# Decay rows from one bf16 product of three parts, and a decay matrix with minus one on its diagonal

## The chip, the cores and the metric

The kernel runs on one core of one Trainium2 chip. The metric is the device time of one execution in microseconds, the median of several runs. "PE" is TensorE, "DVE" VectorE, "ACT" ScalarE, "POOL" GpSimd, "SP" SyncE.

## The reference

Two encoder layers over 512 tokens of width 1024. Each layer projects the input, runs a gated delta rule in both directions (8 heads of width 128) beside a windowed attention, merges the two branches, normalizes, and ends in a gated feed-forward part. The change touches only the delta rule. What it computes per chunk, cut to what matters:

```
g = jnp.cumsum(chunks(g), axis=-1)
decay = jnp.exp(jnp.where(lower_incl, g[..., :, None] - g[..., None, :], -jnp.inf))
kk = jnp.einsum("bhnid,bhnjd->bhnij", k, k)
lmat = jnp.where(strict, beta[..., :, None] * kk * decay, 0.0) + eye
t_inv = lax.linalg.triangular_solve(lmat, eye, left_side=True, lower=True, unit_diagonal=True)
u = t_inv @ (v * beta);  w = t_inv @ (k * beta * exp(g));  qk = (q @ k.T) * decay
```

`g` is a small log decay per token, head and direction. The decay matrix needs, for each head and direction, the running sum of `g` laid out along a row and repeated in all partitions (the "decay row"), and the running sum as a column.

## The kernel before, in words

The kernel takes chunks of 128 tokens, so four chunks (`CHUNKS`), and does all four of a head at once in tiles of 128 x 512. Everything is written out by hand: each engine has its own program, and semaphores order them. There is no scheduler; an engine works its queue in the order of the code.

One layer runs through these stages on PE. First the **convolution stage**: 24 units (12 pairs, q, k and v of 8 heads) of 24 products of 128 x 512 each. A unit's result goes from PSUM bank 0 or 1 to ACT (`conv_centre`, L1118), then four dependent steps on DVE (`conv_pair`, L1518), then ACT again (`conv_activate`, L1122), and PE turns it (`qkv_turn`, L634). PE may start a unit only when DVE has done the convolution two units back (`qkv_unit` waits on `conv_step`). Between the pairs lie small jobs: `decay_inputs`, `decay_rates` and `decay_tables` on DVE work out the decays, PE sums them (`decay_sums`, L658, a wait on DVE's last step L1433), and after pair 9 DVE runs `key_scales` (L1464, L1465) and `front_scale` (L1471, L1475) for the first head: a copy of the head's table, and the scaled q (`qn`) and k (`kn`). PE turns these two after pair 10 (`front_turn`, L697), just ahead of unit (11, 0).

Then the **head stage**, eight heads. In each, PE inverts the unit lower triangular matrix in six levels (L762, L773, L778, L781), then forms a residual (L787 to L793), corrects the inverse (L806), and scans the four chunks in both directions (`step` 0 to 3: L837, L849, L855, L828, L821). Pieces of other projections (`fill`, L528 to L530) are set between as cover. The next head's preparation is woven in: `front_turn` behind the residual, `front_rows` for direction 0 at the end of step 0 and for direction 1 in step 1, `front_products` in step 2, `front_back` at the end.

`front_rows` (L706, L708) makes the decay row of one direction in a PSUM bank: for each chunk one f32 product of the head's log decay, a column read with step zero so that it stands in all 128 columns, with a triangular matrix; then one bf16 product that adds a large negative number above or below the diagonal. ACT takes the exponential (`front_decays`, L1147, L1149).

The residual takes, for each direction, one f16 product of 512 columns with minus two on the diagonal (L787), and for each chunk a product of the unit matrix with itself (L791) and two with the matrix `NA`, in two parts (L792, L793). `NA` has plus one on its diagonal: DVE writes it there (L1487).

POOL splits each weight tile of the stream, once it has landed, into two parts: `wh` (L489) and `wl` (L492).

## Time and profile before

| what | value |
|---|---|
| median of 3 runs | 2559.76 us (2557.21 to 2561.8) |
| the profiled execution's own time | 2559.85 us |
| its span in the profile | 2557.9 us |
| mean granted clock of TensorE | 0.985 |
| PE busy | 2411.8 us, 94% |
| PEld (weight load) busy | 1992.5 us, 78% |
| DVE busy | 1139.2 us, 45% |
| ACT busy | 785.6 us, 31% |
| POOL busy | 1134.8 us, 44% |

The span runs from the first to the last recorded instruction. A matmul's duration is its latency: matmuls overlap, so what one costs PE is the distance between two starts, not its duration. An f32 product leaves two records. In the rows, "x4" is a merged run of four records, and what stands in brackets is the idle time of the engine ahead of it and what ended it.

### The profile page before, as it was taken

Reading aid. Unit: us, or ns where it says so; the run is one execution under the profiler, and the core shown is the slowest. Engines: PE = TensorE matmul, PEld = TensorE weight load, DVE = VectorE, ACT = ScalarE, POOL = GpSimd, SP = SyncE. Lnnn points to the kernel's source line nnn. Section 1 sums busy time; section 2 is a strip of 40 time slices with the busy share of each in tenths; the row PEclk is TensorE's granted clock in tenths of the full one; section 3 lists DMA queues with packets and bytes.
Section 4 is the critical chain, followed back from the end, with each engine's and each line's share of the span. In section 5 each row is a group of like instructions: output and inputs, shape, how many; then the busy total and the mean of one; then the engine's idle time right before and its main releaser. Section 6 shows DMA issues by size and latency. Waiting matters only on the chain.

```text
span 2557.9 us, 35595 instructions
## 1 busy us (share of the span) xinstructions
PE 2411.8 (94%) x14240; PEld 1992.5 (78%) x14240; DVE 1139.2 (45%) x2035; ACT 785.6 (31%) x2112; POOL 1134.8 (44%) x674
## 2 busy tenths in 40 slices
PE   8999999998999999999999999999899998999997
PEld 6877877777888778888778778778688876788885
DVE  4667677653334341110256666776533446311103
ACT  3544443463422121110045444444634221111100
POOL 4543322333324556666545432332232246566665
PEclk9999999999999999999999999999999999999999
DMA  3221111111113323332222111111111133233332
GB/s 131 83 75 42 38 42 42 50 39 34 50 40 108 106 73 95 98 99 91 93 99 83 58 43 37 54 43 38 46 34 42 47 111 107 83 99 97 109 99 82
DMA packets 53251, 181.68 MB, mean 71 GB/s; under 512 B 7392, under 2 KB 8032, under 8 KB 53088
## 3 DMA queue, kind: packets, MB, share of 16 engines
q1 hardware_dynamic: 44496, 160.71, 19.9%
q10 hardware_dynamic: 8592, 18.69, 2.3%
q8 instruction: 114, 1.87, 0.3%
q14 instruction: 49, 0.40, 0.0%
HBM read 169.94 MB, written 4.19 MB: 68 GB/s over the span
## 4 chain that ended last, share of the span: by engine, by line
PE 79%; DVE 11%; ACT 4%; issue 3%; DMA 1%; POOL 1%; ACTq 0%; DVEq 0%; SPq 0%; POOLq 0%
PE PS L528 20%; PE PS L530 20%; PE PS L529 20%; DVE Y L1617 3%; PE PS L888 3%; PE PS L944 3%; PE PS L930 1%; DMA w_raw<-stream 1%; PE PS L762 1%; PE PS L849 1%; ACT DT L1149 1%; PE PS L706 1%; PE PS L773 1%; DVE V L1605 1%; PE PS L837 1%
## 5 line engine op out<-in xcount | busy, mean ns | idle before, releaser
L489 POOL TENSOR_SCALAR wh<-w_raw 128x1024 fp32r<-128x1024 f32 (+1 forms) x301 | 324.4, 1078 | 1316.2 <-DMA w_raw<-stream 1315.7
L492 POOL TENSOR_TENSOR wl<-w_raw,wh 128x1024 fp32r<-128x1024 f32 (+1 forms) x301 | 721.5, 2397 | 25.1
L528 PE MATMUL PS<-xh,wh 128*128 128x512 f32 x1664 | 688.1, 414 | 23.2 <-POOL wl L492 7.2
L530 PE MATMUL PS<-xl,wh 128*128 128x512 f32 x1664 | 657.5, 395 | 0.0
L529 PE MATMUL PS<-xh,wl 128*128 128x512 f32 x1664 | 656.0, 394 | 0.0
L528 PEld LDWEIGHTS PS<-xh,wh 128*128 128x128 f32 x1664 | 318.1, 191 | 82.8 <-POOL wl L492 8.5
L530 PEld LDWEIGHTS PS<-xl,wh 128*128 128x128 f32 x1664 | 316.6, 190 | 68.8
L529 PEld LDWEIGHTS PS<-xh,wl 128*128 128x128 f32 x1664 | 318.7, 192 | 54.5
L1518 DVE SCALAR_TENSOR_TENSOR conv_acc<-PS,cw,conv_acc 128x510 f32<-128x510 f32 x192 | 143.9, 749 | 122.0 <-ACT conv_acc L1118 116.8
L1865 DVE TENSOR_TENSOR hf<-sg,PS 128x512 f32<-128x512 f32 x44 | 30.3, 688 | 358.6 <-PE PS L530 358.6
L528 PE MATMUL PS<-wh,hh 128*128 128x512 f32 x352 | 139.6, 396 | 3.2 <-POOL wl L492 3.2
L529 PE MATMUL PS<-wh,hl 128*128 128x512 f32 x352 | 139.4, 396 | 0.0
L530 PE MATMUL PS<-wl,hh 128*128 128x512 f32 x352 | 139.4, 396 | 0.0
L1756 DVE SCALAR_TENSOR_TENSOR x<-x,PS 128x1024 f32<-128x1024 f32 x12 | 14.6, 1220 | 278.5 <-PE PS L530 278.5
L1605 DVE TENSOR_TENSOR V<-PS,lev_mask 128x512 f16<-128x512 f32 x192 | 123.6, 686 | 13.1 <-PE PS L762 10.3
L1195 ACT CAST X<-PS 128x512 f16<-128x512 f32 x128 | 73.5, 585 | 132.3 <-PE PS L781 126.1
L1352 ACT ACTIVATE hh<-hf 128x512 fp32r<-128x512 f32 x44 | 27.8, 633 | 252.9 <-DVE hf L1865 252.9
L1617 DVE TENSOR_TENSOR Y<-PS,Y 128x512 f16<-128x512 f32 x128 | 85.5, 689 | 27.0 <-PE PS L773 26.9
L1683 DVE TENSOR_REDUCE att<-PS 128x4 f32<-128x1024 f32 (+1 forms) x32 | 47.7, 1490 | 102.4 <-PE PS L893 80.3
L1337 ACT ACTIVATE ln_rs<-ln_rs 128x1 f32<-128x1 f32 x16 | 3.2, 203 | 292.7 <-DVE ln_rs L1779 292.7
L773 PE MATMUL PS<-V,X 128*128 128x128 f16 x768 | 76.0, 222 | 15.1 <-DVE V L1605 5.8
L1275 ACT ACTIVATE pr<-PS,att 128x256 f32<-128x256 f32 (+1 forms) x128 | 65.8, 528 | 74.0 <-DVE att L1686 73.9
(249 smaller groups left out, 4064.7 us busy)
## 6 DMA issues: line engine op xcount, KB each, us to landing
w_raw<-stream SPq DMA_DIRECT2D x300, 512.0 KB, 3.5
x<-x_in ACTq DMA_DIRECT2D x6, 512.0 KB, 7.0
qx<-qx ACTq DMA_DIRECT2D x48, 64.0 KB, 2.0
raw<-raw ACTq DMA_DIRECT2D x32, 64.0 KB, 2.1
ln_g<-ln_rows ACTq DMA_DIRECT2D x4, 512.0 KB, 4.3
ln_b<-ln_rows ACTq DMA_DIRECT2D x4, 512.0 KB, 5.4
x_park<-x ACTq DMA_DIRECT2D x4, 512.0 KB, 4.9
x<-x_park ACTq DMA_DIRECT2D x4, 512.0 KB, 6.4
```

The costliest lines, as they stand in the source:

```text
L489: nc.gpsimd.tensor_scalar(wh[s][:, w], w_raw[s][:, w], 1.0, 1.0, ALU.mult, ALU.mult).then_inc(w_hi_done, 1)
L492: nc.gpsimd.tensor_tensor(wl[s][:, w], w_raw[s][:, w], wh[s][:, w].bitcast(F32), ALU.subtract).then_inc(split_done, 1)
L528: mm(o, ah, bh, start=first, stop=False)
L529: mm(o, al, bh, start=False, stop=False)
L530: return mm(o, ah, bl, start=False, stop=last)
L773: ins = mm(PS[:, 3 * r + 1, c * P:(c + 1) * P], X[r][:, c, :], V[r][:, c, :], start=True, stop=True)
L888: ins = mm(PS[:, j, q * P:(q + 1) * P], qx[:, g // 2 * GQ + q, b * P:(b + 1) * P], kz[:, g, (lo + j) * P:(lo + j + 1) * P], start=q == 0, ...
L944: ins = mm(PS[:, 7, q * HD:(q + 1) * HD], pT[:, j, q * P:(q + 1) * P], v_tok[:, lo + j, g * HD:(g + 1) * HD], start=j == 0, stop=j == hi - ...
L1195: copy(X[r][:].rearrange("p c t -> p (c t)"), PS[:, 3 * r + 2, :]).then_inc(x_upd[r], 1)
L1518: STT(conv_acc[s][:, lo:hi], PS[:, s, lo + d:hi + d], w, conv_acc[s][:, lo:hi], ALU.mult, ALU.add).then_inc(conv_step, 1)
L1605: TT(V[r][:], bank(3 * r), rows(y_mask[r][lev]), ALU.mult).then_inc(v_ready[r], 1)
L1617: TT(Y[r][:], bank(3 * r + 1), Y[r][:], ALU.add).then_inc(y_upd[r], 1)
```

## The change

The decay row now comes from sums that are already made. DVE writes the negated running sums, three times side by side, into `cum_cols` (in `decay_tables`, from PSUM; before, it wrote the plain decays into the table as `T_G`). PE turns them once a layer (`turn_sums`, four products, behind unit (8, 0)), so that 96 partitions hold three copies (32 partitions each, 16 of them in use, one for each head and direction) of the sums along 512 tokens. DVE splits them in six operations (`split_sums`, behind pair 9) into three bf16 parts, one for each 32 partitions of `cum_rows`. `front_rows` is then one bf16 product: a column of `pick` with ones at the three rows that belong to the head and direction, read with step zero, against `cum_rows`. The product that adds the mask stays.

The decay matrix `NA` now has minus one on its diagonal (`minus_id`, and the first level's mask is minus one there), so that its product with `Y` already holds one of the two `-Y` that the residual needs: the product with minus two goes, and the unit matrix is added in one product of 512 columns instead of four of 128.

```diff
@@ front_rows (TensorE)
-                    pe.wait_ge(head_cols, m + 1)
-                    for c in range(CHUNKS):
-                        mm(PS[:, 4 + r, c * P:(c + 1) * P], ht[m % 2][:, T_G, r, c:c + 1].broadcast_to([P, P]), tri[r],
-                           start=c == 0, stop=False, skip_group_check=True)
+                    pe.wait_ge(cum_split, (l + 1) * 6)
+                    n = r * HEADS + m % HEADS
+                    mm(PS[:, 4 + r, :], pick[0:96, n:n + 1].broadcast_to([96, P]), cum_rows[0:96, :],
+                       start=True, stop=False, skip_group_check=True)
@@ once a layer (TensorE, behind unit (8, 0))
+                def turn_sums():
+
+                    pe.wait_ge(gate_dve, l * 19 + 11)
+                    for c in range(CHUNKS):
+                        ins = nc.tensor.transpose(PS[0:96, 5, c * P:(c + 1) * P], cum_cols[:, c, :], ident)
+                    ins.then_inc(cum_turned, 1)
@@ residual (TensorE)
-                        mm(PS[:, 3 * r, :], minus_two[:], Y[r][:].rearrange("p c t -> p (c t)"), start=True,
+                        mm(PS[:, 3 * r, :].rearrange("p (c t) -> p c t", c=CHUNKS), id_16[:], rows(id_16[:]), start=True,
                            stop=False, skip_group_check=True)
                         for c in range(CHUNKS):
                             o = PS[:, 3 * r, c * P:(c + 1) * P]
-                            mm(o, id_16[:], id_16[:], start=False, stop=False, skip_group_check=True)
@@ start (VectorE)
-            TS(minus_two[:], ident, -2.0, None, ALU.mult).then_inc(ready_bf, 1)
+            TS(minus_id[:], ident, -1.0, None, ALU.mult).then_inc(ready_bf, 1)
+            nc.vector.tensor_reduce(pick[:], ident.rearrange("p (w n) -> p n w", w=4)[:, 0:2 * HEADS, :],
+                                    mybir.AxisListType.X, ALU.max).then_inc(ready_bf, 1)
@@ decay_rates (VectorE)
+                    nc.vector.memset(cum_cols[:], 0.0).then_inc(cum_zero, 1)
@@ decay_tables (VectorE)
-                        ins = TS(tab[:, :, T_G, r, :].rearrange("p h c -> p c h"), sm[8][:, :, r * 8:(r + 1) * 8], -1.0,
-                                 None, ALU.mult)
+                        sums_of = PS[:, 4, r * 32:(r + 1) * 32].rearrange("p (c h) -> p c h", c=CHUNKS).unsqueeze(1)
+                        ins = TS(cum_cols[:].rearrange("p c (w n) -> p w c n", w=3)[:, :, :, r * 8:(r + 1) * 8],
+                                 sums_of.broadcast_to([P, 3, CHUNKS, HEADS]), -1.0, None, ALU.mult)
@@ new, once a layer (VectorE, behind pair 9, ahead of key_scales)
+                def split_sums():
+
+                    whole = PS[0:96, 5, :]
+                    top, mid = cum_rows[0:96, :], cum_mid[0:96, :]
+                    rest = cum_rest[0:96, :]
+                    dve.wait_ge(cum_turned, l + 1)
+                    nc.vector.tensor_copy(top, whole).then_inc(cum_split, 1)
+                    dve.wait_ge(cum_split, l * 6 + 1)
+                    TT(rest, whole, top, ALU.subtract).then_inc(cum_split, 1)
+                    dve.wait_ge(cum_split, l * 6 + 2)
+                    nc.vector.tensor_copy(mid, rest).then_inc(cum_split, 1)
+                    dve.wait_ge(cum_split, l * 6 + 3)
+                    TT(rest, rest, mid, ALU.subtract).then_inc(cum_split, 1)
+                    nc.vector.tensor_copy(cum_rows[32:64, :], cum_mid[32:64, :]).then_inc(cum_split, 1)
+                    dve.wait_ge(cum_split, l * 6 + 5)
+                    nc.vector.tensor_copy(cum_rows[64:96, :], cum_rest[64:96, :]).then_inc(cum_split, 1)
@@ front_nat (VectorE)
-                    nc.vector.copy_predicated(NAT[r][:], rows(ident.bitcast(I32)), rows(ident)).then_inc(nat_done, 1)
+                    nc.vector.copy_predicated(NAT[r][:], rows(ident.bitcast(I32)),
+                                             rows(minus_id[:])).then_inc(nat_done, 1)
@@ constants
-    lows[0] = lows[0] | (i[:, None] == i[None, :])
+    lows[0] = lows[0].astype(np.float32) - np.eye(P)
```

The head's table also loses its sixth part, so that the copy L1471 moves 40 numbers instead of 48.

On TensorE, at the end of step 0 of the second head's scan (`ht` is the head's table, `cst` the triangular matrix, `neg_bf` the mask, `S` the state), before:

```order
L849 MATMUL PS<-VS1_150,kn0_113 128x128 [waits vs_ready1]
L706 MATMUL PS<-cst_62,ht1_156 128x128 [waits head_cols,kT_ready,qT_ready]
L706 MATMUL PS<-cst_62,ht1_156 128x128 x3
L708 MATMUL PS<-neg_bf0_74,id_bf_71 128x512
L828 MATMUL PS<-S00_141,kT0_117 128x128 [waits s_ready0]
```

and now, at the same place of a head's scan:

```order
L865 MATMUL PS<-VS1_155,kn0_118 128x128 [waits vs_ready1]
L721 MATMUL PS<-cum_rows_75,pick_74 128x512 [waits cum_split,kT_ready,qT_ready]
L723 MATMUL PS<-neg_bf0_76,id_bf_71 128x512
L844 MATMUL PS<-S00_146,kT0_122 128x128 [waits s_ready0]
L844 MATMUL PS<-S10_148,kT0_122 128x128 [waits s_ready1]
```

Four f32 products of 128 columns became one bf16 product of 512 columns, and the wait on `head_cols` became one on `cum_split`. The work ahead of them (L849, now L865) and behind them (L828, now L844) stands where it stood.

On VectorE, between the convolutions of pair 9 and pair 10 (`rn` are the norms, `raw` the projected q and k, `tab` the table), before:

```order
L1518 SCALAR_TENSOR_TENSOR conv_acc1_93<-PS,cw_76,conv_acc1_93 128x510 [waits conv_step]
L1464 RECIPROCAL rn_84<-rn_84 128x64 [waits gate_act]
L1465 TENSOR_SCALAR rn_84<-rn_84 128x32 [waits gate_dve]
L1471 COPY ht0_155<-tab_83 128x48 [waits gate_dve]
L1475 TENSOR_TENSOR qn_112<-raw_90,rn_84 128x512
L1475 TENSOR_TENSOR kn0_113<-raw_90,rn_84 128x512
L1518 SCALAR_TENSOR_TENSOR conv_acc0_92<-PS,cw_76,conv_acc0_92 128x510 [waits conv_centred]
```

and now:

```order
L1480 CAST cum_rows_75<-PS 96x512 [waits cum_turned]
L1482 TENSOR_TENSOR cum_rest_104<-PS,cum_rows_75 96x512 [waits cum_split]
L1484 CAST cum_mid_105<-cum_rest_104 96x512 [waits cum_split]
L1486 TENSOR_TENSOR cum_rest_104<-cum_rest_104,cum_mid_105 96x512 [waits cum_split]
L1487 COPY cum_rows_75<-cum_mid_105 32x512
L1489 CAST cum_rows_75<-cum_rest_104 32x512 [waits cum_split]
L1502 RECIPROCAL rn_86<-rn_86 128x64 [waits gate_act]
L1503 TENSOR_SCALAR rn_86<-rn_86 128x32 [waits gate_dve]
L1509 COPY ht0_160<-tab_85 128x40 [waits gate_dve]
L1513 TENSOR_TENSOR qn_117<-raw_92,rn_86 128x512
L1513 TENSOR_TENSOR kn0_118<-raw_92,rn_86 128x512
L1557 SCALAR_TENSOR_TENSOR conv_acc0_94<-PS,cw_78,conv_acc0_94 128x510 [waits conv_centred]
```

Six operations stand ahead of the reciprocal, each but one with a wait on the one before it; all that follows in DVE's queue, the convolution of pair 10 among it, stands behind them.

## Rows read from the trace of the kernel before

**Rows 1.** The page: busy time of the engines, and the chain that ended last.
```profile
PE 2411.8 (94%) x14240; PEld 1992.5 (78%) x14240; DVE 1139.2 (45%) x2035; ACT 785.6 (31%) x2112; POOL 1134.8 (44%) x674
...
PE 79%; DVE 11%; ACT 4%; issue 3%; DMA 1%; POOL 1%; ACTq 0%; DVEq 0%; SPq 0%; POOLq 0%
```

**Rows 2.** Instruction groups by form, TensorE: busy us, mean ns, idle before.
```profile
L706 PE MATMUL PS<-cst,ht 128*128 128x128 f32 x256 | 33.8, 275 | 0.0
...
L791 PE MATMUL PS<-id 128*128 128x128 f16 x128 | 23.1, 220 | 0.0
```

**Rows 3.** Timeline, head 0, first steps of the scan: start, duration, engine, line.
```profile
213.94 0.52 DVE L1655 COPY S<-PS 128x128 f32<-128x128 f32 x2 [2.48 <-PE PS L849]
213.96 1.06 PE L706 MATMUL PS<-cst,ht 128*128 128x128 f32 x8
...
214.85 0.38 PE L708 MATMUL PS<-neg_bf,id_bf 128*128 128x512 bf16 x1
...
215.07 0.61 PE L828 MATMUL PS<-S,kT 128*128 128x128 f32 x4
...
217.19 0.37 ACT L1226 ACTIVATE VS<-PS,bdl 128x128 f32<-128x128 f32 x1
...
218.28 0.61 PE L849 MATMUL PS<-VS,kn 128*128 128x128 f32 x4
```

**Rows 4.** Timeline of TensorE, residual of head 0.
```profile
204.93 0.39 PE L787 MATMUL PS<-Y,minus_two 128*128 128x512 f16 x1
...
205.82 0.38 PE L787 MATMUL PS<-Y,minus_two 128*128 128x512 f16 x1
```

**Rows 5.** Timeline of TensorE between convolution units 10 and 11, layer 0.
```profile
158.26 0.60 PE L697 MATMUL PS<-cst,kn 128*128 128x128 f32 x4
158.62 0.48 PE L528 MATMUL PS<-xh,wh 128*128 128x512 f32 x1
```

**Rows 6.** Waits of TensorE: us in total, times, longest.
```profile
PE PS L697 <- DVE kn L1475: 4.9, 3, 1.8
```

**Rows 7.** Timeline of VectorE around its block for pair 9, layer 0.
```profile
146.50 3.10 DVE L1518 SCALAR_TENSOR_TENSOR conv_acc<-PS,cw,conv_acc 128x510 f32<-128x510 f32 x4 [2.74 <-ACT conv_acc L1118]
151.87 0.55 DVE L1464 RECIPROCAL rn<-rn 128x64 f32<-128x64 f32 x1 [2.27 <-ACT rn L1112]
152.45 0.60 DVE L1465 TENSOR_SCALAR rn<-rn 128x32 f32<-128x32 f32 x1
...
153.79 0.69 DVE L1475 TENSOR_TENSOR kn<-raw,rn 128x512 f32<-128x512 f32 x1
154.40 3.10 DVE L1518 SCALAR_TENSOR_TENSOR conv_acc<-PS,cw,conv_acc 128x510 f32<-128x510 f32 x4
```

**Rows 8.** Timeline of GpSimd in the same stretch.
```profile
149.49 1.05 POOL L489 TENSOR_SCALAR wh<-w_raw 128x1024 fp32r<-128x1024 f32 x1 [2.40 <-DMA w_raw<-stream]
150.62 2.40 POOL L492 TENSOR_TENSOR wl<-w_raw,wh 128x1024 fp32r<-128x1024 f32 x1
155.39 1.05 POOL L489 TENSOR_SCALAR wh<-w_raw 128x1024 fp32r<-128x1024 f32 x1 [2.37 <-DMA w_raw<-stream]
156.52 2.39 POOL L492 TENSOR_TENSOR wl<-w_raw,wh 128x1024 fp32r<-128x1024 f32 x1
```

**Rows 9.** Instruction groups by form, VectorE.
```profile
L1722 DVE COPY pT<-PS 128x512 f32<-128x512 f32 x48 | 31.4, 682 | 0.2 <-PE PS L930 0.2
...
L1379 DVE CAST id_bf<-cst 128x128 bf16<-128x128 f32 x1 | 1.0, 984 | 0.0
```

**Rows 10.** Busy time by stretch; TensorE's granted clock stands after the engines.
```profile
103.70:107.00 3.30, 3.30 (x9) 2.55 (x9) 2.00 (x3) 2.28 (x3) 3.06 (x2) 0.50 0.00 0
456.00:460.00 4.00, 3.98 (x26) 3.17 (x27) 1.98 (x3) 1.01 (x2) 2.58 (x2) 1.00 0.00 0
```

**Rows 11.** Timelines of TensorE: two starts after a wait.
```profile
102.50 0.63 PE L658 MATMUL PS<-sm,cst 128*128 128x32 f32 x4 [1.84 <-DVE sm L1433]
...
456.02 0.65 PE L697 MATMUL PS<-cst,kn 128*128 128x128 f32 x4 [1.59 <-DVE kn L1475]
```

More of the change, by code:

```diff
@@ L110 @@
         ISSUED[_h, _s] = STEPS[_n][0]
-T_G, T_NEG_CUM, T_EG, T_NEG_EG, T_BETA, T_NEG_BETA = range(6)
+T_NEG_CUM, T_EG, T_NEG_EG, T_BETA, T_NEG_BETA = range(5)
 SMALL = 8
@@ L152, in trunk @@
         id_16 = place("id_16", [P, P], F16)
-        minus_two = place("minus_two", [P, P], F16)
+        minus_id = place("minus_id", [P, P], F32)
+        pick = place("pick", [P, 2 * HEADS], BF16)
+        cum_rows = place("cum_rows", [P, SEQ], BF16)
         neg_bf = [place(f"neg_bf{r}", [P, P], BF16) for r in range(2)]
@@ L162, in trunk @@
         neg_snk = place("neg_snk", [P, DEPTH * 16], F32)
-        tab = place("tab", [P, HEADS, 6, 2, CHUNKS], F32)
+        tab = place("tab", [P, HEADS, 5, 2, CHUNKS], F32)
         rn = place("rn", [P, 2 * HEADS, CHUNKS], F32)
@@ L182, in trunk @@
         ba = place("ba", [P, CHUNKS, 32], F32, big + 83 * KB)
+        cum_cols = place("cum_cols", [P, CHUNKS, 3 * 32], F32, big + 94 * KB)
+        cum_rest = place("cum_rest", [P, SEQ], F32, big + 96 * KB)
+        cum_mid = place("cum_mid", [P, SEQ], BF16, big + 98 * KB)
         baT = place("baT", [32, SEQ], F32, big + 87 * KB)
@@ L220, in trunk @@
         OT = [head_buf(f"OT{r}", [P, P]) for r in range(2)]
-        ht = [head_buf(f"ht{s}", [P, 6, 2, CHUNKS]) for s in range(2)]
+        ht = [head_buf(f"ht{s}", [P, 5, 2, CHUNKS]) for s in range(2)]
         egl = [[head_buf(f"egl{s}{r}", [P, CHUNKS]) for r in range(2)] for s in range(2)]
@@ L731, in _ @@
                             decay_sums()
+                        if i == 8 and s == 0:
+                            turn_sums()
                         if i == U_QKV // 2 - 1 and s == 0:
@@ L1537, in _ @@
                     if i == 9:
+                        split_sums()
                         key_scales()
```

10 lines of the change are left out of this document (7 added, 3 removed).

## The prediction

> **What bounds the kernel now.** I read the page first. PE is busy 94% of the span, the chain that ended last is 79% PE, and no other engine is busy over 45% [rows 1]. So a product taken off PE is time gained, unless PE comes sooner to something that is not ready. Then the groups by form, for what goes [rows 2], and timelines for its pace, since durations overlap [rows 3, 4]. Then the waits of PE, for what is already late [rows 6]. Last, the place where the new VectorE work is put, on PE, DVE and POOL together [rows 5, 7, 8].
>
> **What goes from PE.** In front_rows the four f32 products start at 213.96 and the mask product at 214.85, so they take 0.89 us; the mask product, bf16 with 512 columns, takes from 214.85 to 215.07, 0.22 us [rows 3]. The new product has the same form as the mask product, so I price it at 0.22 and its gain at 0.67. There are 256 records of L706 [rows 2], two for each product, four products each time: 32 times. 32 x 0.67 = 21.4 us. A stationary operand in bf16 read with step zero is not in the trace. From below it costs nothing beyond the 0.22; from above it is what the f32 ones cost, 0.22 each and 0.89 for four, and then nothing is gained. The f32 column has step zero too and shows no idle [rows 2], so I take 0.22.
>
> The residual of one direction takes 0.89 us, from 204.93 to 205.82, for one product of 512 columns and twelve of 128 [rows 4]. Take 0.22 for the first, and the twelve cost (0.89 - 0.22) / 12 = 0.056 each. Afterwards one of 512 and eight of 128 are left: 0.22 + 0.45 = 0.67, a gain of 0.22. L791 has 128 products, four for each of 32 residuals [rows 2]: 32 x 0.22 = 7.1 us. Together 28.5 us.
>
> **What comes on PE.** turn_sums is four f32 products of the turning kind, twice. Four of them take PE from 158.26 to 158.62 in one place, and the row's own 0.60 is latency [rows 5]; I take 0.44 at the most, so 0.9 us for both layers. 27.6 is left.
>
> **Where PE comes too soon in the heads.** (1) Direction 0's front_rows was the cover for the copies of the state. Their run ends at 214.46, and the second product of L828 that reads the last of them starts 0.22 after the first, at 215.29 before and 214.62 now: 0.16 to spare, no wait. (2) Direction 1's covered the last VS, ready at 217.56. L849 starts at 218.28, and its second product 0.22 later: 217.83 now, 0.27 to spare [both rows 3]. (3) The residual covers the scaled k that front_turn reads. In three of the 14 heads with a next one PE already waits for it, 4.9 us in all [rows 6]; there, DVE's kn hangs on nothing that moves, so the 0.44 gained on both directions goes into a longer wait: 1.3 us. In some other heads kn is late though PE does not yet wait; I put as much on them, between 0 and 3 us. 2.6 us lost, 25.0 left.
>
> **The new VectorE chain.** This is where the sum turns. Behind the convolution of pair 9 (from 146.50, 3.10 long, to 149.60) DVE stood idle for 2.27 us until ACT's root arrived at 151.87, and then needed until 154.40 for key_scales and front_scale [rows 7]. The six operations of split_sums fall in that hole, but do not fit. The first two read PSUM: 0.68 like the copy L1722 [rows 9], and about 0.7, which with two semaphore steps ends near 151.05. The next reads and writes SBUF only, and POOL's wl runs from 150.62 to 153.02 [rows 8]. What such a clash does stands in the trace: L1465, 32 columns, began at 152.45 and ended at 153.05, with wl's end, while the reciprocal ahead of it ran on [rows 7, 8]. And the cast L1379, 128 columns SBUF to SBUF, took 0.98 where the 512 from PSUM take 0.68 [rows 9]. So the third operation ends at about 153.4, the fourth (0.69) at 154.1, the last two at about 154.7 (0.2 to 0.4 each), the reciprocal at 155.3. Now POOL's next pair is there, wh from 155.39 to 156.44 and wl from 156.52 to 158.91 [rows 8]. L1465, the table copy, qn and kn all work in SBUF. At most two or three of them slip in between the two; kn comes behind wl whichever way it falls, and ends near 160.1 instead of 154.40, which is 5.7 late.
>
> What waits behind it: the convolution of unit (10, 0), 3.10 long, ends at 163.2 instead of 157.50. PE's unit (11, 0) waits for exactly that, and would start at 158.62 [rows 5]. So 1.1 us of slack are used up and PE stands for 4.6 us, in each layer: 9.2. The two layers run the same code in the same order. All that comes later (unit (11, 1), the first head's front) hangs on unit (11, 0) and moves with it. Bounds: if the third operation were not held, kn would end near 157.5 (3.1 late, 2.0 lost a layer); if one more pair of POOL came between, it would be held until about 164.8 (some 10 us late, 9 lost).
>
> The Trainium skill ("SBUF - State Buffer", section "SBUF: two separate sides") says that VectorE and GpSimd share a pair of ports by an exclusive lock, which a VectorE operation takes when it has two SBUF inputs, or one and runs in a two-port mode. By it the two-input subtraction is held whatever the cast does; if the cast is not in such a mode, the case of 3.1 us follows. For the one-input L1465 the trace agrees: 0.60 us with wl running [rows 7, 8].
>
> **The clock.** After a wait of 1.84 us (L658) the granted clock was 0.50 from 103.70 to 107.00; after one of 1.59 us (L697) it was 1.00 [rows 10, 11]. A stand of 4.6 us is far beyond the first. 3.3 us at half speed give away 1.65; in each layer: 3.3 us.
>
> **Free edits.** The memset in decay_rates (384 columns, about 0.4) stands ahead of the chain on which L658 waits 1.84 us [rows 11]. Its first operation is one of those that POOL holds, so most of the 0.4 falls into a hold: I take 0, bound 0 to 0.9 a layer. The start (a reduction and a negation, some 0.4 us) lies in DVE's idle time ahead of the first convolution. The 40-wide table copy and PSUM as the source of decay_tables gain nothing PE waits for. The changed diagonal costs nothing.
>
> **Sum.** -28.5 + 0.9 + 2.6 + 9.2 + 3.3 = -12.5 us. The profiled execution took 2559.85 (1.95 around its span of 2557.9), equal to the median of 2559.76 within 0.1: **2547.3 us**.
>
> **Rivals.**
> - *The split hides, or nearly.* The third operation is not held and the chain catches up: 2.0 lost a layer, perhaps a half-speed stretch: 27.6 - 2.6 - 4.0 = 21.0, so 2539, down to 2535 when nothing is lost. For it: DVE's hole of 2.27 us. Against: L1465's hold. Chance 0.27.
> - *One more pair of POOL in the way*, or the longer waits for kn now pass the point between 1.59 and 1.84 us where the clock falls. The former costs 4.5 more a layer, the latter three times 1.65. 2552 to 2556. Against the former: with PE standing, POOL gets no new tile. Chance 0.14.
> - *The pick product costs what it replaces* (rows of 96 partitions, step zero): 21.4 gone, 2569, **slower**. It decides from 0.61 us a product: 32 x (0.61 - 0.22) is the 12.5 gained. Against it: L706 reads with step zero at full pace. Chance 0.03.
> - *The heads' cover is really thinner*: waits at L828 and L849 take 0.3 to 0.5 of each 0.67: 2555 to 2560. Against: 0.16 and 0.27 to spare in head 0. Chance 0.06.
>
> **How the numbers follow.** The forecast holds 0.50 (its own range 2543 to 2551). 0.2% is 5.1 us, about what this measurement can tell from nothing: faster means under 2554.6. Faster: 0.50 + 0.27 + 0.10 = 0.87. Same: 0.04 of the second rival and 0.05 of the last: 0.09. Slower: 0.03 of the third and 0.01 of the last: 0.04. The range reaches into the first two rivals: 2535 to 2554.
>
> **What would show it.** 32 records of the pick product, 0.22 us ahead of the mask's; 0.67 us for a residual; DVE's third split operation ending with POOL's wl; kn ending about 5.7 us later against pair 9's convolution; an idle time of 4 to 5 us ahead of unit (11, 0) in both layers, and 0.50 granted behind it; L697's waits at 6.2 us or more. It is wrong if unit (11, 0) starts without a wait, or if L844 or L865 show one in step 0 or 1.

## The result: 6 us instead of 12.5, and the profile after

| | kernel before | changed kernel |
|---|---|---|
| median of 20 runs each, in turn on one chip | 2563.3 us | 2558.17 us (2549.38 to 2569.37) |
| ratio, 95% interval | | 0.9977 (0.9968 to 0.9987) |
| profiled execution, its span | 2559.85, 2557.9 us | 2558.27, 2556.5 us |
| mean granted clock, profiled execution | 0.985 | 0.978 |

The ratio is 5.9 us, between 3 and 8: faster by more than the runs' noise, but by half of the 12.5 forecast, and 2558.2 lies outside the range of 2535 to 2554. Twelve further runs gave 2557.03, with the same ratio. Some 4 us of the distance are no fault of the steps: the three runs shown ahead of the prediction were low ones, and over 72 runs in later comparisons, on four chips, the kernel before stands at 2563.75 us. (One more run, of 11043 us, is in the slow state and left out.) So the gain is what has to be explained, 5.9 against 12.5.

The page of the changed kernel, lines that answer to [rows 1]:

```profile
span 2556.5 us, 34922 instructions
PE 2395.8 (94%) x13896; PEld 1963.8 (77%) x13896; DVE 1160.8 (45%) x2050; ACT 786.8 (31%) x2112; POOL 1133.9 (44%) x674
PE 76%; DVE 13%; ACT 5%; issue 2%; DMA 1%; POOL 1%; ACTq 0%; DVEq 0%; SPq 0%; POOLq 0%
```

PE's busy time fell by 16.0 us while the span fell by 1.4. The chain that ended last is less PE than before, and more DVE.

The work that went did go. PE's groups by form (count, sum of durations, mean ns):

```profile
L721 PE MATMUL PS<-cum_rows,pick 96*128 96x512 bf16 x32 | 12.4, 386 | 0.0
L808 PE MATMUL PS<-Y,NAh 128*128 128x128 f16 x128 | 17.7, 219 | 0.0
```

PE's timeline (start, duration, what), first the residual of both directions of head 0, then the end of step 0:

```profile
213.48 0.39 PE L804 MATMUL PS<-id 128*128 128x512 f16 x1
...
214.15 0.38 PE L804 MATMUL PS<-id 128*128 128x512 f16 x1
...
222.02 0.38 PE L721 MATMUL PS<-cum_rows,pick 96*128 96x512 bf16 x1
222.24 0.38 PE L723 MATMUL PS<-neg_bf,id_bf 128*128 128x512 bf16 x1
222.46 0.60 PE L844 MATMUL PS<-S,kT 128*128 128x128 f32 x4
```

32 pick products, each 0.22 us ahead of the mask product, and 0.67 us from one direction's residual to the next: the two paces foreseen from [rows 3, 4] hold to the hundredth. L844 follows without a wait.

Now VectorE's timeline in the changed kernel behind pair 9, which answers to [rows 7]:

```profile
148.91 3.11 DVE L1557 SCALAR_TENSOR_TENSOR conv_acc<-PS,cw,conv_acc 128x510 f32<-128x510 f32 x4 [2.73 <-ACT conv_acc L1134]
151.93 0.68 DVE L1480 CAST cum_rows<-PS 96x512 bf16<-96x512 f32 x1
152.64 0.69 DVE L1482 TENSOR_TENSOR cum_rest<-PS,cum_rows 96x512 f32<-96x512 f32 x1
153.36 2.33 DVE L1484 CAST cum_mid<-cum_rest 96x512 bf16<-96x512 f32 x1
155.73 0.69 DVE L1486 TENSOR_TENSOR cum_rest<-cum_rest,cum_mid 96x512 f32<-96x512 f32 x1
...
157.22 0.56 DVE L1502 RECIPROCAL rn<-rn 128x64 f32<-128x64 f32 x1
157.81 1.01 DVE L1503 TENSOR_SCALAR rn<-rn 128x32 f32<-128x32 f32 x1
158.95 2.86 DVE L1513 TENSOR_TENSOR qn<-raw,rn 128x512 f32<-128x512 f32 x1
161.73 0.68 DVE L1513 TENSOR_TENSOR kn<-raw,rn 128x512 f32<-128x512 f32 x1
```

And GpSimd's in the same stretch, against [rows 8]:

```profile
153.02 2.40 POOL L500 TENSOR_TENSOR wl<-w_raw,wh 128x1024 fp32r<-128x1024 f32 x1
157.72 1.06 POOL L497 TENSOR_SCALAR wh<-w_raw 128x1024 fp32r<-128x1024 f32 x1 [2.31 <-DMA w_raw<-stream]
158.87 2.40 POOL L500 TENSOR_TENSOR wl<-w_raw,wh 128x1024 fp32r<-128x1024 f32 x1
```

The cast L1484, SBUF to SBUF, took 2.33 us and ended with POOL's `wl` (155.42); the others of its width took 0.69. qn was held by the next `wl`. kn ends 10.39 us behind the convolution of pair 9, against 4.88 before: 5.5 late, where 5.7 was foreseen. PE's timeline at the same place, against [rows 5]:

```profile
159.79 0.60 PE L642 MATMUL PS<-cst,conv_act 128*128 128x128 f32 x4
161.87 0.66 PE L712 MATMUL PS<-cst,qn 128*128 128x128 f32 x4 [1.47 <-DVE qn L1513]
162.47 0.66 PE L712 MATMUL PS<-cst,kn 128*128 128x128 f32 x4
165.48 0.80 PE L536 MATMUL PS<-xh,wh 128*128 128x512 f32 x1 [2.36 <-DVE conv_acc L1557]
...
166.93 0.63 PE L536 MATMUL PS<-xh,wh 128*128 128x512 f32 x1
...
168.21 0.63 PE L536 MATMUL PS<-xh,wh 128*128 128x512 f32 x1
```

The window on it, against [rows 10] (the granted clock is the third number from the end):

```profile
164.30:171.10 6.80, 5.62 (x13) 4.46 (x14) 4.09 (x6) 2.94 (x6) 2.94 (x2) 0.50 0.00 0
```

From L642 to unit (11, 0) PE takes 5.69 us where it took 1.23 (157.39 to 158.62): 4.46 lost (4.6 foreseen), with two rests in it and not one, 1.47 us ahead of the turn of qn and 2.36 ahead of the unit. In layer 1 it is 4.50. Then, in layer 0, the granted clock is 1.2 GHz for 6.8 us, not for 3.3: L536 starts 1.28 us apart instead of 0.69, and the unit takes 8.21 us instead of 5.56. The clock took 2.65 us here, where 1.65 were foreseen. In layer 1 the stretch lasted 3.4 us.

The changed kernel's waits of PE, against [rows 6] (sum, times, longest):

```profile
PE PS L536 <- POOL wl L500: 16.1, 7, 3.6
PE PS L689 <- ACTq L1087: 11.0, 4, 5.2
PE PS L712 <- DVE kn L1513: 9.7, 6, 2.0
```

Waits for kn doubled on the page, from 4.9 us in 3 to 9.7 in 6. One profile exaggerates: in three profiles of each kernel the rests of over 0.9 us ahead of kn within the heads sum to 4.9, 6.6 and 5.1 us before, and to 9.0, 8.9 and 7.9 now. The waits in the scan did not grow: L865 waits 7.1 us in 12 places, and L849 waited 7.0 in 12.

### The profile page after: what moved, and what is told of

Same layout as the page of the kernel before. It is cut to its first block, busy times and chain, and to the rows that moved or that the text cites. A ratio compares the mean times of both kernels' runs of the same rounds, so it can differ in the third digit from the quotient of the medians.

```text
span 2556.5 us, 34922 instructions
## 1 busy us (share of the span) xinstructions
PE 2395.8 (94%) x13896; PEld 1963.8 (77%) x13896; DVE 1160.8 (45%) x2050; ACT 786.8 (31%) x2112; POOL 1133.9 (44%) x674
## 4 chain that ended last, share of the span: by engine, by line
PE 76%; DVE 13%; ACT 5%; issue 2%; DMA 1%; POOL 1%; ACTq 0%; DVEq 0%; SPq 0%; POOLq 0%
PE PS L536 20%; PE PS L538 19%; PE PS L537 19%; DVE Y L1657 3%; PE PS L960 3%; PE PS L904 3%; PE PS L946 1%; ACT DT L1165 1%; DMA w_raw<-stream 1%; PE PS L865 1%; DVE conv_acc L1557 1%; PE PS L779 1%; PE PS L790 1%; DVE V L1645 1%; PE PS L853 1%
## 5 line engine op out<-in xcount | busy, mean ns | idle before, releaser
L536 PE MATMUL PS<-xh,wh 128*128 128x512 f32 x1664 | 691.7, 416 | 28.5 <-POOL wl L500 7.8
L536 PEld LDWEIGHTS PS<-xh,wh 128*128 128x128 f32 x1664 | 319.9, 192 | 90.3 <-POOL wl L500 9.1
L536 PE MATMUL PS<-wh,hh 128*128 128x512 f32 x352 | 139.4, 396 | 3.2 <-POOL wl L500 3.2
L960 PEld LDWEIGHTS PS<-v_tok,pT 128*128 128x128 f32 x640 | 79.3, 199 | 12.9 <-issue 11.3
```

Source lines behind the costliest of these rows:

```text
L536: mm(o, ah, bh, start=first, stop=False)
L960: ins = mm(PS[:, 7, q * HD:(q + 1) * HD], pT[:, j, q * P:(q + 1) * P], v_tok[:, lo + j, g * HD:(g + 1) * HD], start=j == 0, stop=j == hi - ...
```

## How the clock is read off the runs

Each run records the mean granted clock over its span. A stretch at half speed can cost PE half of its length, so (1 - clock) x span bounds what the clock took, and time less that is called the time "at full clock" (in the table the mean over the runs, beside the median of the times themselves). The bound is too high, since PE is not busy in all of such a stretch: unit (11, 0) above lost 2.65 us in 6.8, and not 3.4. Within one kernel, from run to run, the time falls by about 2000 us for 1.0 of clock over the 20 runs of the changed kernel (clocks from 0.974 to 0.983), and by about 1400 over the 72 of the kernel before (0.979 to 0.986), and not by 2560. So a thousandth is 1.4 to 2.6 us, and where two kernels differ in clock, the last column sets them apart by up to 1.2 us a thousandth too much.

| kernel | runs | median | mean clock | clock's share | at full clock |
|---|---|---|---|---|---|
| before | 72 | 2563.75 | 0.9825 | 44.8 | 2518.8 |
| changed | 20 | 2558.17 | 0.9785 | 55.1 | 2502.4 |
| changed, again | 12 | 2557.03 | 0.9791 | 53.4 | 2503.4 |
| residual half alone | 12 | 2560.72 | 0.9822 | 45.4 | 2515.3 |
| chain alone | 6 | 2572.49 | 0.9823 | 45.4 | 2527.6 |
| rows half (with chain) | 12 | 2555.28 | 0.9812 | 48.1 | 2508.0 |
| changed + chain spread | 6 | 2546.37 | 0.9803 | 50.0 | 2496.0 |
| changed + fillers | 12 | 2557.63 | 0.9811 | 48.4 | 2510.3 |
| changed + memset moved | 7 | 2557.39 | 0.9791 | 53.3 | 2502.6 |
| changed + later turn | 6 | 2547.11 | 0.9792 | 53.0 | 2493.9 |
| the same, residual as before | 5 | 2548.83 | 0.9820 | 45.8 | 2503.2 |
| changed + spread, memset, later turn | 5 | 2533.70 | 0.9818 | 46.1 | 2487.1 |
| the same, residual as before | 4 | 2534.95 | 0.9838 | 41.2 | 2494.3 |
| before + later turn | 11 | 2558.09 | 0.9816 | 46.9 | 2511.5 |

At full clock by this bound the change gains 15.4 to 16.4 us; with 1.0 of clock worth 2000 it is about 14, with 1400 about 12. The forecast without its clock term was 15.8. Against that the clock took 8.6 to 10.3 us more by the bound, 7 to 8 at 2000 and about 5 to 6 at 1400, where 3.3 was put down.

## The experiments

**The changed kernel again** (no edit; twelve runs with a profile). 

> The changed kernel once more, beside the three others, on their chip. The theory (T1): at full clock the change saves about 24 us (front rows 21.4, residual 7.1, less the turning and waits for kn), and the new VectorE chain behind pair 9 takes back about 4.5 us a layer in a wait of TensorE ahead of unit (11, 0), and a stretch at half speed behind it. The rest of the missing gain lies in the clock: half-speed stretches were 114 us long in the first profile of it against 68 before. Expect 0.9977 again within 0.002, and more half-speed time than in the kernel before. Rival (T2): the products of front rows or of the residual cost more than their pace in the trace says, and the clock has nothing to do with it: then the granted clock of this run is 0.985, as in the kernel before, with the same small gain.


2557.03 us, ratio 0.9977 (0.9965 to 0.9989); waits for kn 10.9 us in 7. The gain of 6 us stands, and the mean clock is 0.9791, far from the 0.985 of theory T2.

**The chain spread.**

```diff
-                        if i == 8 and s == 0:
+                        if i == 7 and s == 0:
                             turn_sums()
@@ split_sums(part): part 0 is the first three operations, part 1 the last three
+                    if i == 7:
+                        split_sums(0)
@@ behind pair 8, after key_norms()
+                        split_sums(1)
```

> The changed kernel with the turning of the sums behind unit (7, 0) and the six split operations in two parts, three behind pair 7 and three behind pair 8, instead of all behind pair 9. T1: TensorE's wait ahead of unit (11, 0) goes from about 4 us to nothing in both layers, and the half-speed stretch behind it goes too: 9 us from the wait and 3.3 to 6.8 us from the clock, 12 to 16 us faster than the changed kernel, ratio to the kernel before about 0.992. T2 (the chain is not what costs): within 3 us of the changed kernel.


2546.37 us, ratio 0.9934 (0.9919 to 0.9948), 10.7 less than the changed kernel beside it, somewhat under the 12 to 16 expected. PE's timeline, at the place where it had stood for 1.47 and 2.36 us:

```profile
157.30 0.60 PE L642 MATMUL PS<-cst,conv_act 128*128 128x128 f32 x4
157.73 0.60 PE L712 MATMUL PS<-cst,qn 128*128 128x128 f32 x4
158.17 0.60 PE L712 MATMUL PS<-cst,kn 128*128 128x128 f32 x4
```

No wait is left. The held cast is still there, and a second hold with it, each in a place with room (VectorE of this kernel):

```profile
127.23 2.28 DVE L1485 CAST cum_mid<-cum_rest 96x512 bf16<-96x512 f32 x1
139.52 2.37 DVE L1489 COPY cum_rows<-cum_mid 32x512 bf16<-32x512 bf16 x1
```

So the chain costs 10 to 11 us where the change put it, 7 to 9 of them without the clock.

**The residual half alone** (the kernel before, with the unit matrix first and minus one on the diagonal of `NA`).

```diff
-                        mm(PS[:, 3 * r, :], minus_two[:], Y[r][:].rearrange("p c t -> p (c t)"), start=True,
+                        mm(PS[:, 3 * r, :].rearrange("p (c t) -> p c t", c=CHUNKS), id_16[:], rows(id_16[:]), start=True,
-                            mm(o, id_16[:], id_16[:], start=False, stop=False, skip_group_check=True)
```

> The kernel before with the second half of the change alone: minus one on the diagonal, and the residual with one product of 512 columns and eight of 128 for each direction instead of one and twelve. T1: 32 x 0.22 = 7.1 us come off TensorE, and up to 1.3 to 2.6 us go into waits for kn: 4.5 to 6 us faster, ratio 0.998, with the granted clock near 0.985. Rival: the waits for kn, grown past 1.84 us in three heads, bring half-speed stretches, and nothing is left.


2560.71 us, ratio 0.9989 (0.998 to 0.9999): 2.9 us, not the 4.5 to 6. Its waits of PE for kn show where the rest went:

```profile
PE PS L697 <- DVE kn L1474: 10.0, 7, 2.0
```

They grew by 3 to 5 us (4.9 in [rows 6]), so that of 7.1 us saved 2 to 4 are left; the runs say 3.3 to 3.5 without the clock, which fell by 0.0003 only.

**The chain alone** (the kernel before with memset, turn and split, whose result is not read).

```diff
@@ front_rows of the changed kernel, back to the four f32 products
-                    pe.wait_ge(cum_split, (l + 1) * 6)
-                    n = r * HEADS + m % HEADS
-                    mm(PS[:, 4 + r, :], pick[0:96, n:n + 1].broadcast_to([96, P]), cum_rows[0:96, :],
-                       start=True, stop=False, skip_group_check=True)
+                    pe.wait_ge(head_cols, m + 1)
+                    for c in range(CHUNKS):
+                        mm(PS[:, 4 + r, c * P:(c + 1) * P], ht[m % 2][:, T_G, r, c:c + 1].broadcast_to([P, P]), tri[r],
+                           start=c == 0, stop=False, skip_group_check=True)
```

> The kernel before with the additions alone: the memset, the sums turned by TensorE behind unit (8, 0), the six split operations on VectorE behind pair 9; the decay rows are made from the four products as before and nothing reads the split sums. By the prediction's steps it costs 0.9 + 9.2 + 3.3 = 13.4 us. T1 now: 0.9 for the turning, 8.9 for the waits ahead of unit (11, 0), up to 0.8 for the memset ahead of the decay chain, and 3.3 to 7 of clock: 14 to 18 us slower, ratio 1.0055 to 1.007. T2 (other places lose it): under 8 us.


2572.49 us, ratio 1.0039 (1.0025 to 1.0053), so 8.9 slower than before, of it 8.8 at full clock. The forecast had 0.9 + 9.2 for turn and wait, so this step's price holds within 1.3 us, while the expectation of 14 to 18, with the clock and more on top, was too high. The mean clock did not fall here, 0.9823 against 0.9825, though both new waits have their stretch at half speed in this kernel's profile: 3.4 us in layer 0 and 6.8 in layer 1, the other way round than in the changed kernel's. So the stretches that the forecast counted are there, and yet they are not what lowers the changed kernel's mean clock.

**Fillers in the chain's wait.**

```diff
                     if i == U_QKV // 2 - 2:
+                        for _ in range(7):
+                            mm(PS[:, 6, :].rearrange("p (c t) -> p c t", c=CHUNKS), id_bf[:], rows(neg_bf[0][:]),
+                               start=True, stop=True, skip_group_check=True)
                         front_turn(l * HEADS, 0)
+                        ... ten more
```

> The changed kernel with 17 bf16 products of 512 columns added per layer behind unit (10,0) (7 ahead of the turn of head 0's q and k, 10 behind it): their result is read by no one, and they lie in the 5.7 us for which TensorE waits for the split chain, about 17 x 0.22 = 3.7 us of work, so the wait stays as it is and only TensorE's rest goes. Theory 1 (what is missing of the forecast is the clock, which falls after such waits): unit (11,0) keeps full speed, its products start 0.69 us apart and not 1.28, the half-speed time of the profiled run falls by 7 to 13 us, and the median falls by 3 to 6 us against the changed kernel's 2557. Rival 2 (the clock's stretches come by themselves, not from this wait): no change within 2 us, and stretches still at that place. Rival 3 (the added products delay the turns behind them): up to 4 us slower.


PE's timeline at the wait:

```profile
158.99 2.32 PE L760 MATMUL PS<-neg_bf,id_bf 128*128 128x512 bf16 x10
161.51 0.50 PE L536 MATMUL PS<-xh,wh 128*128 128x512 f32 x1 [0.20 <-DVE conv_acc L1563]
```

and the window on unit (11, 0) behind it:

```profile
161.50:167.10 5.60, 5.59 (x25) 4.58 (x26) 3.00 (x4) 2.90 (x6) 1.89 (x1) 1.00 0.01 3
```

At the place itself theory 1 holds: PE waits as long for VectorE, but works meanwhile, and unit (11, 0) takes 5.6 us at 2.4 GHz instead of 8.21. In layer 1 there is no stretch behind the wait either. All eight profiles of kernels that have the bare wait (the changed one in its three, chain alone, rows half, memset moved, and the later turn with both residuals) show a stretch behind it in both layers, 9.4 us for both together in the mean; of the nine without the bare wait none does. The runs' clock rose from 0.9791 to 0.9811, worth 3 to 5 us. Yet the median is 2557.63 and the ratio 0.9978 (0.9967 to 0.999), no gain: without the clock the kernel is 5 to 7 us slower. One of its rows of waits has moved in code that the fillers don't touch, PE standing with nothing to wait for that the profile shows:

```profile
PE PS L966 <- issue: 13.2, 8, 2.4
```

against 8.5, 7.3 and 8.3 us at the same line (L960) in the changed kernel's three profiles. By these profiles that is some 5 us; why those waits grew stays open. The net expectation of 3 to 6 us fell.

**The rows half** (the changed kernel with the residual and the mask as before).

```diff
-                        mm(PS[:, 3 * r, :].rearrange("p (c t) -> p c t", c=CHUNKS), id_16[:], rows(id_16[:]), start=True,
+                        mm(PS[:, 3 * r, :], minus_two[:], Y[r][:].rearrange("p c t -> p (c t)"), start=True,
+                            mm(o, id_16[:], id_16[:], start=False, stop=False, skip_group_check=True)
```

> The decay rows from the pick product, with all that feeds it (memset, turn, split chain), and the residual and the mask as before: the other half of the change beside the run with the residual alone. Against the run with the chain alone (2572.5 us) it differs in nothing but the front rows, 32 x 0.67 = 21.4 us of TensorE at full clock. Theory 1: at full clock all of that comes, and the granted clock falls from that run's mean of 0.982 to about 0.979, as in the changed kernel, which costs 7 to 8 us: 2558 to 2561 us, with kn waits that are longer and more in number, and half-speed stretches in heads that had none. Rival 2 (the front rows were partly hidden: heads wait elsewhere in their stead): the clock stays at 0.982 and a head is shortened by less than 1.2 us, the same 2558 to 2562 us. Rival 3 (the two halves don't add up, the missing gain is at where they meet): 2551 to 2554 us.


2555.28 us, ratio 0.9968 (0.9957 to 0.998), faster than the 2558 to 2562 of theories 1 and 2 and slower than the 2551 to 2554 of rival 3. Against the chain alone that is 17.2 us less, 18.6 to 19.6 without the clock, and the clock is 0.0011 lower. Theory 1 gets the gain, nearly, and the sign of the clock, but the clock fell by a third of what it said, and the waits for kn did not grow: 5.1 us in 4 in this kernel's profile. And this kernel with one half of the change is as fast as the whole (2557.03, with intervals that overlap): on top of the rows the residual half brought nothing that shows.

**The later turn.**

```diff
-                    if more:
-
-                        pe.wait_ge(x_upd[1], n * 7 + 7)
-                        front_turn(n + 1, 1 - s)
                     fill(share(h, "T"))
+                    if more:
+
+                        pe.wait_ge(x_upd[1], n * 7 + 7)
+                        front_turn(n + 1, 1 - s)
```

> The changed kernel with the turn of the next head's q and k (with the wait for kn in it) behind the fill of stage T and not ahead of it, so that TensorE has projection products where it waited 9.7 us for kn in 6 heads. Theory 1: the waits for kn in the heads are gone and with them the half-speed stretches in their wake; 4 to 10 us less than the changed kernel's 2557, granted clock 0.980 to 0.983 by the runs' mean. Rival 2 (the turn that comes later makes what follows it late): a wait of as much at the key products or the mask of the next head, no change within 2 us. Rival 3 (kn waits cost what the profile shows and no clock hangs on them): 1.5 to 4 us less, clock 0.979.


2547.11 us, ratio 0.9932 (0.9916 to 0.9948): 9.9 less than the changed kernel. The waits of its PE at this line:

```profile
PE PS L712 <- DVE kn L1513: 3.0, 4, 0.9
```

The time is in theory 1's range, and its reason is wrong: the clock is 0.9792, as in the changed kernel, and all of the gain is at full clock (9.5 us). The waits for kn fell by 6.7 us, so they are worth at least what they last, and in the mean no fall of the clock hangs on them. Rival 3 had the clock right and the size (1.5 to 4) far too small; from where the last 3 us come isn't traced.

**All three edits**: the later turn, the chain spread, and the memset moved (that edit stands at the last experiment).

> All three edits on the changed kernel: the turn of the cumulated sums behind unit (7,0) with its split in two parts behind pairs 7 and 8, the memset of the columns behind pair 4 instead of ahead of the decay chain, and the turn of the next head's q and k behind the fill of stage T. Theory 1 (chain 10 us, kn waits with their clock 4 to 10, memset about 1): 2536 to 2542 us, the fastest so far, clock 0.981 to 0.984. Rival 2 (the clock falls as often whatever is spread): 2543 to 2547 us, like the run with the spread chain alone, clock 0.980. Rival 3 (the later turn makes the next head late): 2548 or more.


2533.70 us, ratio 0.9879 (0.9862 to 0.9895), clock 0.9818: the fastest, 30 us below the kernel before, and better than any of the expectations.

**The later turn with the residual as before** (the edits of the later turn and of the rows half together).

> The changed kernel with the later turn of q and k (no wait for kn is left in a head) and with the residual and the mask as before. It differs from the run with the later turn alone (2547.1 us, 2493.9 at full clock) by the residual half. Theory 1 (where heads wait for kn, TensorE's saving in the residual turns into a longer wait for kn, which is why that half gave 3.3 us alone and 4.7 on top of the rows and not 7.1): without those waits the whole 32 x 0.22 = 7.1 us show, so 2501 us at full clock, 2553 to 2555 us at the same granted clock. Rival 2 (the residual's product is slower or hidden by something else than kn): 3 to 5 us, 2550 to 2552 us.


2548.83 us, ratio 0.9942 (0.9928 to 0.9956); at full clock 2503.2. So with the waits for kn cut to 3 us or less the residual half is worth 9.3 us at full clock (6.1 if a thousandth is 1.4 us), against 4.6 to 5.6 (2.3) in the kernel as changed: theory 1 holds on the waits. But the clock is 0.9820 against 0.9792, and the half nets 1.7 us, which the intervals don't tell from nothing.

**The kernel before and the changed one, profiled again.**

> The kernel before once more, for a second profiled execution. Theory 1 (the change itself lowers the clock, at places that the change touches or shortens): half-speed time again near 68 us, and within the heads 7 us or less, against the changed kernel's 10 and 14 us there. Rival 2 (where stretches of half speed fall differs as much from run to run as between the two kernels): 75 us or more, with stretches of 6.8 us at the ends of the attention part, where the first profile of the kernel before had 3.4.

> A third profiled execution of the kernel before. The same expectations as for the second.

> A third profiled execution of the changed kernel. Theory 1: half-speed time 88 to 99 us, with stretches in the heads of layer 1 in the wake of the waits for kn and of the wait for NAT's part at the head's start, as in the first two. Rival 2: under 85 us, with other places than in the first two.


The time at half speed, summed from the trace's record of the granted clock, by part of the kernel (to the residual of head 0; from there to that of head 7; to that of head 8, which holds the feed-forward part and layer 1's convolutions; to that of head 15; to the end without the last 20 us):

| profile | sum | to head 0 | to 7 | to 8 | to 15 | to the end |
|---|---|---|---|---|---|---|
| before | 68.2 | 10.2 | 3.4 | 34.1 | 0 | 20.5 |
| before, second | 75.1 | 10.2 | 0 | 44.4 | 0 | 20.5 |
| before, third | 71.6 | 10.2 | 3.4 | 30.7 | 0 | 27.3 |
| changed | 99.0 | 17.1 | 0 | 41.0 | 10.2 | 30.7 |
| changed, again | 92.1 | 6.8 | 0 | 47.8 | 10.2 | 27.3 |
| changed, third | 109.2 | 17.1 | 6.8 | 54.6 | 0 | 30.7 |

(The 114 us in the expectation of the first rerun hold the end of the span, the 68 beside them do not; like for like it is 99 against 68.) The kernels stand apart (72 and 100 us in the mean), as theory 1 has it, but not where it looked: of the 28 us between the means some 18 lie behind the residuals of heads 7 and 15, 4.6 of them at layer 1's new wait and much of the rest in code that both kernels have word for word, 3.5 ahead of head 0, and 7 in the heads of layer 1, where the third profile of the changed kernel has none. What differs in the common code is the length of a stretch at the same wait. Take the wait for ScalarE's queue (ACTq) at the end of head 7; in the kernel before, PE's timeline:

```profile
588.63 0.69 PE L674 MATMUL PS<-cst,o_dn 128*128 128x128 f32 x2 [5.20 <-ACTq L1071]
```

the windows behind it:

```profile
588.40:591.70 3.30, 3.02 (x13) 2.62 (x14) 0.75 (x1) 0.72 (x2) 1.94 (x1) 0.50 0.00 0
591.80:595.20 3.40, 2.98 (x15) 2.33 (x14) 1.50 (x2) 0.00 (x0) 0.00 (x0) 1.00 0.00 0
```

The same wait in the changed kernel, PE's timeline:

```profile
586.10 1.12 PE L689 MATMUL PS<-cst,o_dn 128*128 128x128 f32 x4 [5.19 <-ACTq L1087]
```

and the windows behind it:

```profile
584.30:591.00 6.70, 4.81 (x18) 3.91 (x19) 2.26 (x3) 2.28 (x9) 3.35 (x2) 0.50 0.01 2
591.20:594.40 3.20, 3.20 (x16) 2.61 (x15) 0.00 (x0) 0.00 (x0) 0.00 (x0) 1.00 0.00 0
```

5.20 and 5.19 us of rest, and 3.4 against 6.8 us at 1.2 GHz, the longer one from 1.8 us ahead of the wait's end. The second profile of the kernel before had 6.8 there too. So one profile of each can't tell which edit a stretch belongs to. The Trainium skill ("TensorE: Matmul & The Clock Gate", Part 1, on the clock gate) says that how many products run slow at a kernel's start differs between runs of one kernel. The trace agrees in the middle of a kernel too, with 3.4 or 6.8 us at one wait.

**All edits, with the residual as before** (the edit of the rows half on the version of three edits).

> The fastest version so far (spread chain, memset moved, later turn; 2533.7 us, 2487.1 at full clock, clock 0.9818) with the residual and the mask as before. Theory 1 (the clock that the residual half costs hangs on the rests of TensorE in the kernel, of which this version has the fewest): at full clock 7 to 9 us more, so 2494 to 2496, at a clock of 0.981 to 0.982, 2540 to 2543 us; the residual half is then worth 7 us or more here. Rival 2 (the residual's product itself lowers the granted clock, wherever it runs): clock 0.984 to 0.985 and 2534 to 2537 us, so that the residual half is worth nothing again.


2534.95 us, ratio 0.9891 (0.9878 to 0.9904), clock 0.9838, 2494.3 at full clock. Time and clock are nearest to rival 2, as far as 5 and 4 runs can tell: the residual half gives 7.2 us at full clock, near the 32 x 0.22 (5.0 if a thousandth is 1.4 us), and up to 4.9 go to the clock. The two kernels' intervals overlap, so what it nets is not told from nothing. By these runs the clock's loss doesn't hang on the rests that the edits remove.

**The kernel before with the later turn** (the same edit as above).

> The kernel before, with nothing but the turn of the next head's q and k put behind the fill of stage T. It waits 4.9 to 6.6 us for kn in 3 or 4 heads. Theory 1 (a wait for kn is worth its length and no clock): 4 to 7 us less than the kernel before, 2557 to 2560 us, clock 0.982 to 0.983. Rival 2 (the later turn brings more than the wait, since it also gives the chain behind it room): 8 us or more less.


2558.09 us, ratio 0.9982 (0.9973 to 0.999): 5.7 less than before, as theory 1 had it. The fastest version is 24.4 us faster than this one, which has the later turn but not the change.

**The memset alone, moved** to behind pair 4.

```diff
@@ decay_rates
-                    nc.vector.memset(cum_cols[:], 0.0).then_inc(cum_zero, 1)
@@ behind the pairs
+                    if i == 4:
+                        nc.vector.memset(cum_cols[:], 0.0).then_inc(cum_zero, 1)
                     if i == 5:
                         decay_rates()
```

> The changed kernel with nothing but the memset of the columns moved from ahead of the decay chain to behind pair 4. In the profile it made that chain 0.76 us longer in layer 0 and 0.03 in layer 1, by having the chain's second instruction held by GpSimd. Theory 1 (its own length only): 0.8 us less or no difference that shows, 2555.5 to 2558 us, clock 0.979. Rival 2 (the longer rest of TensorE there also costs clock, as the stretch of 6.8 us in the first profile has it): 2 to 4 us less, 2553 to 2555.


2557.39 us, ratio 0.9967 (0.9954 to 0.998), no difference that shows from 2557 to 2558; clock 0.9791. Theory 1 holds.

## Why the prediction was wrong, by its steps

The direction was right; the size of the gain was not. The step that failed is **the clock**, 3.3 us for two stretches of 3.3 us. Measured are 5 to 10 us more than before, by what a thousandth is worth, and a part of them in places that no step spoke of. It failed twice. In layer 0 the stretch at unit (11, 0) was 6.8 us and not 3.3 in two of three profiles; over eight profiles with that wait the two layers' stretches sum to 9.4 us, not 6.6. And the term counted only stretches behind the new wait, as if the others (19 in the first profile of the kernel before) were a constant: over the runs the clock has a spread of 0.974 to 0.983 in one and the same kernel, and its mean fell by 0.004. By the kernels with parts of the change, that fall is 0.0002 for the chain with its waits, which was all that the term priced, 0.0011 for the rows, and 0.0025 for the residual half on top of them, to which no step gave a clock. Nor is there such a point as the prediction set between waits of 1.59 and 1.84 us: behind the wait of 1.84 to 1.90 us at L658 in layer 0 the granted clock was 0.50 in one profile of the kernel before and 1.00 in two.

Beside the 3.3 put down for it, the clock explains 2 to 7 of the 6.6 us that the gain fell short. Where it is the smaller number, up to 4 us are missing in the other terms: the rows and the residual together gave less than their pace says.

- **The price of the rows, 21.4.** Right in pace, 0.22 us a product; 18.6 to 19.6 by the runs with and without them. Where the other 2 to 3 us went isn't traced; waits for kn were not longer in the kernel with the rows half.
- **The residual, 7.1.** Right in pace (0.67 a direction), and near in the sum where little waits (7.2 and 9.3 by the bound, 5.0 and 6.1 if a thousandth is 1.4 us). In the kernel as changed it brought 4.6 to 5.6 at full clock, since longer waits for kn take a part, and then nothing in time, since the clock fell.
- **The waits for kn, 2.6.** Near: by the three profiles of each they grew by 3.1 us (5.5 to 8.6), in the heads named and one or two more. The first profile of each alone would have said 4.8.
- **The cover in the heads.** Right: no new wait at L844 or L865, 0.3 and 7.1 us in 2 and 12 places as before.
- **The split chain, 9.2, and the turn, 0.9.** Right: the hold by POOL's `wl`, kn 5.5 late, 4.46 and 4.50 us of PE lost in the two layers; 8.8 at full clock with the chain alone, where 10.1 was foreseen. The Trainium skill ("SBUF — State Buffer", section "SBUF: two separate sides") lets VectorE's operation take the shared ports in a two-port mode or with two SBUF inputs. The trace agrees for a one-input operation: the cast L1484 was held and took 2.33 us, and in the kernel with the chain spread the copy L1489 was held too, 2.37 us. So the rival that rested on its being free fell.
- **The memset, 0.** PE's wait for its chain grew by 0.76 us in layer 0 and 0.03 in layer 1 (over both layers 4.5, 3.9 and 4.6 us in three profiles, against 3.7, 3.7 and 3.8 before), inside the bound, and moving it changed nothing that shows. VectorE's timeline in layer 0, with L1444 held by POOL's `wl` (98.76 to 101.13):

```profile
97.85 0.38 DVE L1440 MEMSET cum_cols<- 128x384 f32 x1
...
98.77 2.44 DVE L1444 SCALAR_TENSOR_TENSOR sm<-sm,sm 128x64 f32<-128x64 f32 x1
```

The sum with measured sizes: -28.5 for the products, +8.8 for turn, memset and chain (by their own kernel), +3.1 for kn, -16.6 us; the runs say -15.4 to -16.4 at full clock by the bound, and -12 to -14 if a thousandth is worth 1.4 to 2.0 us. With 8.6 to 10.3 for the clock it is -6.3 to -8.0, and the result is -5.9.

Of the rivals, the last (waits at L828 and L849, 2555 to 2560) has the measured time in its range by coincidence: those waits are as before. The second, of 2552 to 2556, named the longer waits for kn and the clock; that is half of the reason, since those waits came, and the later turn shows them to have no part in the mean clock.

**What stays open** is why the residual half lowers the granted clock. In three pairs of kernels it does, by 0.0020 to 0.0028 (changed against rows half; later turn; all edits), and alone on the kernel before by 0.0003 only. The two kernels of a pair ran on different chips; against the kernel before on its own chip the falls are 0.0025, 0.0027 and 0.0014, the last from 5 and 4 runs with a standard error of some 0.0008. Removing the kn waits didn't stop it, and removing the chain's at most made it smaller. No run here separates the new form of the product from PE's having less to do in each head. Nor is it shown why a wait has one length of stretch behind it in one execution and twice that in another.

## What to carry to other kernels

Take the clock as a term of its own, and take it from many runs: where one execution's clock differs by 0.009 from another's in the same kernel, a profile of each kernel can't say what an edit does to it; the time without the clock could be forecast from rows here, to within about 4 us, and the clock's share beside it wants a range of its own, some 10 us wide. Where TensorE's work shrinks by a few tenths of a microsecond ahead of a wait, ask in how many heads the wait is nearly there, not only where it is; here moving the waiting instruction behind independent products gave 10 us. And a chain that an engine runs in a hole pays for every operation that can be held: spread over two holes, this one left no wait of TensorE ahead of unit (11, 0).

## What the runs showed of the hardware

- A cast on VectorE from SBUF to SBUF, one input, f32 to bf16, was held by GpSimd's two-input operation: 2.33 us, where the cast of the same width with PSUM as source took 0.68; a bf16 copy of 32 partitions likewise, 2.37 against 0.28.
- A stationary operand in bf16 read with step zero, on 96 rows, runs at the full pace, 0.22 us for 512 columns.
- The mean granted clock of one kernel on one core spread from 0.974 to 0.983 in 20 runs, and the time went with it: 2549 to 2569 us.
- At one and the same wait (5.2 us) the granted clock was 1.2 GHz for 3.4 us in some executions and for 6.8 in others; a wait of 2.0 us for kn was followed by 3.4 us at half speed in some executions (1533.1 in the changed kernel's) and by none in others.
- Products whose result nobody reads kept the clock too: with 17 of them in the wait, unit (11, 0) ran at 2.4 GHz, and in all eight profiles with the bare wait the granted clock fell behind it in both layers.
- How much time went with the granted clock differed between kernels: about 2000 us for 1.0 of clock over 20 runs of one, about 1400 over 72 of another.
